# Pooling units last in the first projection, their sliding sums in the attention, their products behind it

## The diff under test

The six query units follow the keys, then come the values, and the pooling units are last (10 and 11). The sliding sums and means stand on POOL behind the last weights that it prepares ahead of the attention, so they run during it; their two work rows are the rotation's work tile and its table, which are free by then, and `upad`, `dT` and `rsm0` get other places so that nothing overlaps the attention's tiles. The pooling products on TensorE stand behind the attention, and so do the instructions of ACT and VectorE that read them. The first unit of the output projection takes its k-tiles in the order 2 to 7, 0, 1 and waits for the pooling's two tiles behind tile 7.

```diff
-        upad, ptmp = part(bf, PB, 2, UPW), part(bf, PB + 2 * UPW, 2, UPW)
-        dT = part(bf, PB + 4 * UPW, 2, T)
-        nrm0, rsm0 = part(bf, PB + 2 * T, T), part(bf, PB + 3 * T, 6, P)
+        nrm0, rsm0 = part(bf, PB + 2 * T, T), part(ssq, 0, 6, P)
+        dT, upad = part(bf, PB + 3 * T, 2, T), part(bf, PB + 5 * T, 2, UPW)
+        wsum = [v.rearrange("p a b -> p (a b)")[:, 0:UPW] for v in (rt, rope)]
...
-        S0, L0_Q, L0_POOL, L0_V = {}, range(4, 10), (2, 3), (10, 11)
+        S0, L0_Q, L0_V, L0_POOL = {}, range(2, 8), (8, 9), (10, 11)
...
             for u in range(0, first["wout", 0, 0] + 2):
                 lower(u)
-                (u == 6 to 11: window_sums, window_means, wider_sums between the units)
+            pool.wait_ge(*when(("set", "icnt"), 16))
+            pool.wait_ge(*when(("in0", "rotated"), 8))
+            for i in range(2):
+                key = ("in0", "U", L0_POOL[i])
+                pool.wait_ge(gfree[group_of(key) % 4], group_of(key) // 4 + 1)
+                window_sums(i)
+                if i:
+                    wider_sums()
+                window_means(i, 0)
+                window_means(i, 1)
+                pool.sem_inc(PH["in0", "pooled"], 1)
...
             inputs("in0", S0, L0_V, (hhi, hlo), 12, lambda n: X_CTX, h_ready=("norm0", "h"))
-            pe.wait_ge(*when(("in0", "pooled"), 1))
+            pe.wait_ge(*when(("in0", "rotated"), 8))
+            pe.wait_ge(*when(("in0", "vdone"), 2))
+            all_groups(IN0_END)
+            pair_attention()
+            pe.wait_ge(*when(("in0", "pooled"), 2))
             pe.wait_ge(*when(("set", "poolw"), 64))
             for i in range(2):
                 a, g = plan["pool", i]
+                if g % 4 == 3:
+                    pe.wait_ge(*when(("att0", "ofree"), len(PA0.use)))
                 take_group(g)
                 for t0, w in X_CTX:
                     mm = pe.matmul(G[g % 4][:, t0:t0 + w], poolw[:, i, :], dT[:, i, t0:t0 + w], start=True, stop=True)
                 aux(mm)
-            pe.wait_ge(*when(("in0", "rotated"), 8))
-            pe.wait_ge(*when(("in0", "vdone"), 2))
-            all_groups(group_of(("pool", 1)) + 1)
-            pair_attention()
             pe.wait_ge(*when(("att0", "lo"), 12))
             pe.wait_ge(*when(("att0", "ofree"), len(PA0.use)))
-            pe.wait_ge(*when(("in0", "pooldone"), 2))
             wout(0, (hhi, hlo), X_CTX)
...
             def wout(l, rhs, ranges):
-                square(("wout", l), rhs, ranges, ada_groups=ADA_WOUT0 if l == 0 else ())
+                def pooled_tiles():
+                    pe.wait_ge(*when(("in0", "pooldone"), 2))
+
+                square(("wout", l), rhs, ranges, ada_groups=ADA_WOUT0, first_order=(2, 3, 4, 5, 6, 7, 0, 1),
+                       between={7: pooled_tiles})
```

More of the change, by code:

```diff
@@ L372, in build @@
         plan_norm(0)
-        S0, L0_Q, L0_POOL, L0_V = {}, range(4, 10), (2, 3), (10, 11)
-        L0_COLS = {0: [(1024, 128)], 1: [(1152, 128)], 2: [(0, 128)], 3: [(128, 128)],
-                   10: [(1280, 128)], 11: [(1408, 128)]}
+        S0, L0_Q, L0_V, L0_POOL = {}, range(2, 8), (8, 9), (10, 11)
+        L0_COLS = {0: [(1024, 128)], 1: [(1152, 128)], 10: [(0, 128)], 11: [(128, 128)],
+                   8: [(1280, 128)], 9: [(1408, 128)]}
         for i in range(2):
@@ L385, in build @@
         plan_inputs("in0", L0_COLS, L0_V, S0, two=L0_Q, ada=ADA_IN0)
+        IN0_END = cnt["g"]
         plan_aux(("pool", 0))
@@ L981, in _ @@
             L = UPW
-            pa, pb = ptmp[:, 0], ptmp[:, 1]
+            pa, pb = wsum
             def window_sums(i):
@@ L1531, in take_group, with unit @@
                     pe.wait_ge(gfree[g % 4], g // 4)
-            def unit(key, rhi, rlo, ranges, k_tiles=KD, j=0, h_ready=None, between={}):
+            def unit(key, rhi, rlo, ranges, k_tiles=KD, j=0, h_ready=None, between={}, order=None):
                 u, r, g = plan[key]
@@ L1538, in unit @@
                     pe.wait_ge(gfree[g % 4], g // 4 + j)
-                for k in range(k_tiles):
+                order = order or tuple(range(k_tiles))
+                for k in order:
                     if h_ready is not None:
@@ L1543, in unit @@
                         o = G[g % 4][:, t0:t0 + w]
-                        pe.matmul(o, whi[:, u % 2, k], rlo[:, k, t0:t0 + w], start=k == 0, stop=False)
+                        pe.matmul(o, whi[:, u % 2, k], rlo[:, k, t0:t0 + w], start=k == order[0], stop=False)
                         pe.matmul(o, wlo[:, u % 2, k], rhi[:, k, t0:t0 + w], start=False, stop=False)
-                        mm = pe.matmul(o, whi[:, u % 2, k], rhi[:, k, t0:t0 + w], start=False, stop=k == k_tiles - 1)
-                    if k == k_tiles - 1:
+                        mm = pe.matmul(o, whi[:, u % 2, k], rhi[:, k, t0:t0 + w], start=False, stop=k == order[-1])
+                    if k == order[-1]:
                         mm.then_inc(unit_done, 1)
@@ L1839, in causal_attention, with square @@
                     pair_values(C, n - 3)
-            def square(key, rhs, ranges, k_tiles=KD, ada_groups=(), first_ready=None):
+            def square(key, rhs, ranges, k_tiles=KD, ada_groups=(), first_ready=None, first_order=None, between={}):
                 for m in range(KD):
-                    unit(key + (m,), rhs[0], rhs[1], ranges, k_tiles=k_tiles, h_ready=first_ready if m == 0 else None)
+                    unit(key + (m,), rhs[0], rhs[1], ranges, k_tiles=k_tiles, h_ready=first_ready if m == 0 else None,
+                         order=first_order if m == 0 else None, between=between if m == 0 else {})
                     if 0 < m <= len(ada_groups) and ada_groups[m - 1]:
```

## The program it belongs to

```python
a, q, k, v = split_cols(h @ w_in, (POOL_DIM, GQA_Q_DIM, GQA_KV_DIM, GQA_KV_DIM))   # 256, 768, 256, 256
q = axial_rope(rmsnorm(q, q_gain), row, col)
k = axial_rope(rmsnorm(k, k_gain), row, col)
attn = block_attention(q, [kc, k], [vc, v], scale)
out = concatenate([multiscale_pool(a, pool_w, pool_scale), attn]) @ w_out

def multiscale_pool(u, w_grp, ch_scale):      # sliding means over 2, 4, 8, 16 tokens, 64 channels each
    d = win_sum / count - ug
    return einsum("btgc,gcd->btgd", d, w_grp) * ch_scale
```

## Baseline

| | |
|---|---|
| median of three runs | 2565.95 us |
| the profiled execution's own time | 2562.09 us |
| its span | 2560.3 us |
| TensorE busy in the span | 2442.6 us (95%) |
| VectorE, ACT, POOL busy | 994.0, 850.0, 772.1 us |
| TensorE busy, 217 to 370 us (attention of the first layer) | 144.58 of 153.00 us |
| VectorE, ACT, POOL busy there | 93.86, 95.08, 0.00 us |

### Profiler output for the unedited kernel

How to read it: one execution, slowest core, us unless ns; L and a number is a source line. 1 busy time by engine, 2 the same in 40 slices (tenths; PEclk the granted TensorE clock), 3 DMA queues, 4 the chain that set the end, 5 groups by cost and what they waited for, 6 DMA issues and landing times.

```text
span 2560.3 us, 34062 instructions
## 1 busy us (share of the span) xinstructions
PE 2442.6 (95%) x13345; PEld 1917.4 (75%) x13345; DVE 994.0 (39%) x1426; ACT 850.0 (33%) x1382; POOL 772.1 (30%) x413
## 2 busy tenths in 40 slices
PE   6998999899999999799999989999999998999999
PEld 3676667688888888578666768888887755888887
DVE  4356651411122112435446542121436775523322
ACT  3234652322122122233445432222333464322321
POOL 1151001122222222132011234444453451444443
PEclk9999999899999999899989989999999998999999
DMA  7550006322212213421011123333243300333332
GB/s 260 171 166 26 2 1 214 99 62 62 66 57 66 66 56 124 142 69 52 17 19 31 42 74 96 94 97 99 83 106 83 95 2 17 93 97 99 99 95 78
DMA packets 335970, 209.76 MB, mean 82 GB/s; under 512 B 29299, under 2 KB 308444, under 8 KB 335842
## 3 DMA queue, kind: packets, MB, share of 16 engines
q1 hardware_dynamic: 332880, 201.89, 26.9%
q10 hardware_dynamic: 2898, 6.05, 0.7%
q0 software_dynamic: 64, 0.04, 0.0%
HBM read 205.82 MB, written 2.12 MB: 81 GB/s over the span
## 4 chain that ended last, share of the span: by engine, by line
PE 83%; issue 5%; DVE 5%; DMA 3%; ACT 2%; POOL 2%; SPq 0%; DVEq 0%; ACTq 0%; POOLq 0%
PE G L1544 21%; PE G L1545 21%; PE G L1546 21%; PE G L1731 5%; PE G L1759 4%; PE G L1744 4%; DMA raw<-in_l_ada_w_dram 2%; POOL wlo L873 2%; PE G L1615 1%; PE G L1582 1%; PE G L1702 1%; PE G L1777 1%; DVE ssq L2000 1%; PE G L1566 1%; DVE scr L2099 1%
## 5 line engine op out<-in xcount | busy, mean ns | idle before, releaser
L873 POOL TENSOR_TENSOR wlo<-raw,whi 128x1024 fp32r<-128x1024 f32 x282 | 679.6, 2410 | 1555.6 <-ACT whi L1059 1555.6
L1544 PE MATMUL G<-big_a,whi 128*128 128x512 f32 x2016 | 742.9, 368 | 9.6 <-POOL wlo L873 6.5
L1059 ACT ACTIVATE whi<-raw 128x1024 fp32r<-128x1024 f32 x282 | 298.9, 1060 | 1304.4 <-PE G L1546 1121.1
L1545 PE MATMUL G<-big_a,wlo 128*128 128x512 f32 x2016 | 728.6, 361 | 0.0
L1546 PE MATMUL G<-big_a,whi 128*128 128x512 f32 x2016 | 725.3, 360 | 0.0
L1544 PEld LDWEIGHTS G<-big_a,whi 128*128 128x128 f32 x2016 | 380.4, 189 | 87.9 <-issue 14.9
L1545 PEld LDWEIGHTS G<-big_a,wlo 128*128 128x128 f32 x2016 | 380.3, 189 | 63.6 <-issue 6.7
L1546 PEld LDWEIGHTS G<-big_a,whi 128*128 128x128 f32 x2016 | 379.2, 188 | 60.4
L1544 PE MATMUL G<-big_b,whi 128*128 128x512 f32 x856 | 316.0, 369 | 3.1 <-POOL wlo L873 2.3
L1545 PE MATMUL G<-big_b,wlo 128*128 128x512 f32 x856 | 315.5, 369 | 0.0
L1546 PE MATMUL G<-big_b,whi 128*128 128x512 f32 x856 | 314.3, 367 | 0.0
(11 more groups left out here) (244 smaller groups left out, 2280.1 us busy)
## 6 DMA issues: line engine op xcount, KB each, us to landing
raw<-in_l_ada_w_dram SPq DMA_DIRECT2D x96, 512.0 KB, 5.1
raw<-in_l_ffn_w_gate_dram SPq DMA_DIRECT2D x44, 512.0 KB, 3.8
raw<-in_l_ffn_w_up_dram SPq DMA_DIRECT2D x44, 512.0 KB, 3.8
raw<-in_l_ffn_w_down_dram SPq DMA_DIRECT2D x32, 512.0 KB, 4.0
raw<-in_w_up_dram SPq DMA_DIRECT2D x32, 512.0 KB, 4.0
raw<-in_w_down_dram SPq DMA_DIRECT2D x32, 512.0 KB, 3.7
raw<-in_w_in_dram SPq DMA_DIRECT2D x28, 512.0 KB, 3.8
raw<-in_l_w_in_dram SPq DMA_DIRECT2D x24, 512.0 KB, 3.9
```

What stands on the lines that cost most here:

```text
L873: pool.tensor_tensor(wlo[:, u % 2], raw[:, r % RING], whi[:, u % 2].bitcast(F32), ALU.subtract).then_inc(raw_free[r % RING], 1)
L1059: act.activation(whi[:, u % 2], raw[:, r % RING], ACT.Copy).then_inc(hi_done, 1)
L1544: pe.matmul(o, whi[:, u % 2, k], rlo[:, k, t0:t0 + w], start=k == 0, stop=False)
L1545: pe.matmul(o, wlo[:, u % 2, k], rhi[:, k, t0:t0 + w], start=False, stop=False)
```

## Timing with the edit

The kernel needs nearly the same time, 0.33% less.

The changed kernel takes 2561.02 us, the median of 16 runs (2551.93 to 2569.07), against 2569.32 us for the kernel before (16 runs, 2563.1 to 2574.91). The ratio is 0.9967 with a 95% interval from 0.9955 to 0.998: it is faster by 0.33%; the medians are 8.3 us apart, and the interval allows 5 to 12 us.

A forecast was written before the change was run, and what follows sets the result against it. The prediction took TensorE to bound the kernel on both sides of the change, leaving only the seams to win. It summed 5.8 + 2 + 1 - 0.6 - 0.5 to about 8 us, giving 2558 us, from 2550 to 2566.

The forecast's parts named there:

- The seam: Between the projection's last matmul and the attention: only one evacuation, about 1.5 us, remains, so the attention starts 5.8 us earlier.
- the push: In the projection: the transposes and the last rotation, about 2.1 us, move between the units.
- What the 4.53 us of waiting were: Ahead of the attention: TensorE's 4.53 us wait was for the pooling products' VectorE and ACT tail.
- The clock behind the seam: In the attention's first microseconds: a shorter idle stretch before them gives back about 2 us of half clock.
- The second seam: Behind the attention: products of 2.75 us fill 2.09 us idle, sticking out about 0.6 us; the clock gives 1 us back.
- The pooling's ACT and VectorE tail under six k-tiles: In the output projection's first unit: this tail hides under six k-tiles, about 6.3 us.
- POOL beside the attention: In the attention: POOL's sums, nearly 30 us, hardly slow VectorE, which mostly reads PSUM; 0.5 us allowed.
- the way to the other side: In the attention: POOL's traffic stretches VectorE's score evacuations by a third over 30 us; the kernel takes 2570 us.

## Afterwards

### Why the prediction was right in size, and where its steps were off

The main cause: the attention of the first layer starts sooner after the projection and at full clock. The idle time between the two fell from 4.53 to 1.23 us, the distance from the last projection matmul to the first score matmul from 9.27 to 1.23 us, and the attention itself from 151.46 to 147.95 us. Making TensorE wait again at this place (5.99 us idle, nothing else changed) brought the attention back to 151.76 us. The forecast was 8 us less, 2558 us; measured were 8.3 us (0.33%) less, 2561.02 us. That the two sizes agree is in part luck. At the first output unit the forecast's terms make 7.7 us, and 10.6 us were measured there: three steps gave more than forecast and one went the other way.

- **The seam, forecast 5.8 us, measured 7.7 us** (217.36 to 209.68 us). The forecast took 9.4 us from the last projection matmul to the attention, less 2.1 us by which the last rotation and the value transposes, now between the units, would push that matmul back, less 1.5 us for one evacuation. Measured were 9.27, 0.36 (from 208.09 to 208.45) and 1.23 us. The mis-sized term is the push. The steps of the projection before were not at their bare length: the traces show the conditioning products of one step at 2.87 us, where the changed kernel has 1.92, and the steps at 147.74 and 161.65 us took 13.91 and 13.72 us, where all full steps after take 13.39. These are 1.8 us which the changed kernel does not lose. The forecast read the projection's busy share as freedom from such losses.

```profile
123.92 2.87 PE L1582 MATMUL G<-raw,cs 128*32 128x512 f32 x16
```

```profile
125.22 1.92 PE L1577 MATMUL G<-raw,cs 128*32 128x512 f32 x16
```

- **What the 4.53 us of waiting were.** The forecast put the whole wait before the attention down to the pooling products' tail on VectorE and ACT. The trace of the kernel before shows VectorE at the last rotation (slowed to 2.58 us beside POOL's work on a weight tile) and at the last value copy until 214.73 us, and only then at the pooling tiles:

```profile
210.56 2.58 DVE L2082 TENSOR_TENSOR rt<-plain_b,rope 128x512 f32<-128x512 f32 x1
213.17 0.69 DVE L2084 TENSOR_TENSOR plain_b<-rt 128x512 f32<-128x512 f32 x1
213.78 0.95 DVE L2475 COPY vreg<-G 128x768 f32<-128x768 f32 x1
214.87 2.18 DVE L2483 SCALAR_TENSOR_TENSOR big_a<-G,vcol,big_a 128x768 fp32r<-128x768 f32 x2
```

With the products moved and the order of the units kept, the attention still waited 4.94 us, and the seam shrank from 9.27 to 7.11 us only. The misreading did not change the sum, because the order of the units takes the rotation and the copy out of the seam as well.

- **The clock behind the seam, forecast 2 us, measured 3.5 us.** Direction and cause held; the size was too small. In the kernel before, the clock stood at 0.50 over the attention's first 8.64 us, with TensorE busy for 6.70 of them; at 2.4 GHz that work would take half, so an estimate from this row is 3.35 us lost. In the changed kernel the filling of the pipeline (1.23 and 1.94 us idle) does not lower the clock at all. The Trainium skill, page "TensorE: Matmul & The Clock Gate", section "What's actually happening", says that the array's clock follows how busy TensorE has recently been. The traces agree: 0.50 behind 4.53 us idle and behind 5.99 us, 1.00 behind 1.23 us.

```profile
217.36:226.00 8.64, 6.70 (x20) 3.34 (x21) 2.63 (x5) 1.95 (x4) 0.00 (x0) 0.50 0.00 0
```

- **The second seam, forecast 0.4 us gained (1 us of clock less 0.6 us of products), measured 0.6 us lost.** This step failed. The products do fill the wait for the last low part, but the clock still fell, now under the products themselves: 0.53 from 360 to 363 us, and 4.54 us for what takes 2.85 us at full clock. "With TensorE kept busy I expect 1 us back" was right only in two other kernels: with the products moved alone, or with TensorE held at the first seam, they took 2.85 us and the tail was 1.7 us shorter than in the changed kernel. TensorE's work just ahead of the products does not tell the cases apart. Over the 4 us before them it was busy for 3.47 us at full clock both in the changed kernel, where the clock then fell (0.57 over the next 4 us), and in the one that was held, where it did not:

```profile
355.00:359.00 4.00, 3.47 (x25) 2.02 (x25) 1.94 (x6) 0.60 (x1) 0.00 (x0) 1.00 0.01 2
359.00:363.00 4.00, 4.00 (x7) 1.98 (x7) 2.21 (x5) 1.88 (x3) 0.00 (x0) 0.57 0.00 0
```

```profile
365.00:369.00 4.00, 3.47 (x26) 1.94 (x25) 1.94 (x5) 0.60 (x1) 0.00 (x0) 1.00 0.01 2
369.00:372.00 3.00, 3.00 (x11) 1.89 (x11) 2.28 (x5) 2.05 (x4) 0.00 (x0) 1.00 0.00 0
```

The clock fell in the three traces whose attention was at full clock from the start, and not in these two, whose attention had begun at half clock. What makes the difference stays open.
- **The pooling's ACT and VectorE tail under six k-tiles: held.** With the k-tiles in plain order TensorE waited 2.20 us and the first output unit ended 4.0 us later.
- **POOL beside the attention, forecast 0.5 us lost, measured 0.** With POOL's sliding sums left out the attention took 147.96 us against 147.95. So the way to the other side that was named, slower score evacuations, did not happen at all: they took 0.96 and 0.95 us beside POOL as before. The Trainium skill, page "SBUF — State Buffer", section "Who interferes with whom", states that a VectorE instruction with at most one SBUF input, outside the two-port modes, does not contend with GpSimd, and one with two SBUF inputs does when GpSimd reads SBUF. The traces agree: a rotation product with both operands in SBUF took 2.58 us instead of 0.68 beside POOL's low part of a weight tile, which reads SBUF, and the evacuations from PSUM were not slowed.

At the first output unit the changed kernel is thus 10.6 us ahead. The whole is ahead by 8.3 us, with an interval from 5 to 12 us that contains both the 10.6 us and the forecast's 8. The parts do not add up as independent ones: moving the products alone gave 4.0 us of the 11.0 between the projection and the first output unit (ratio of the whole 0.9983, interval 0.9968 to 0.9998), changing the order alone cost 30 us there, as TensorE waited 31.43 us for POOL's sums, and only the two together, with the sums hidden, give 11.0.

### What to carry to other kernels

Put last in a stage the units whose results the next stage does not read, so that the chain of evacuation, norm and rotation of the last needed unit runs under matmuls; then look for what else their consumers hold back, since here the order without the late products lost 30 us. When you price a gap of TensorE, add what the half clock costs behind it: 4.76 us more idle time cost 8.6 us by the end of the attention. One profile each is not enough to see 0.3% in the whole span; compare the stretch that was changed, from one instruction to another.

### What the runs showed of the hardware that was not expected

- The third block from its first norm to its second, the same instructions in all kernels, took about 331.7 us in five of the seven traces, 334.4 in one and 338.3 in another. The granted clock went with it: 0.97 over this stretch in a trace with 331.7 us, 0.96 in the one with 334.4 and 0.95 in the one with 338.3. Single runs of the changed kernel spread by 0.7%, 2551.93 to 2569.07 us; this stretch's 6.6 us would be over a third of that.
- The clock fell to 0.50 for some 3 us at the end of the attention behind gaps of at most 0.3 us, in the three traces whose attention had been at full clock throughout. Of the others, whose attention had begun at half clock, two show no such fall. But with the order of the units changed alone the attention also began at half clock, and the clock was down to 0.50 only 0.6 us after TensorE's last product (400.69 us), where the kernel before kept 1.00 through the same 2.09 us of idle time. So how the attention began is not shown to be the cause.

```profile
401.30:402.78 1.48, 0.00 (x1) 0.00 (x1) 1.28 (x3) 0.70 (x2) 0.00 (x0) 0.50 0.00 0
```

```profile
370.34:372.43 2.09, 0.00 (x1) 0.00 (x1) 1.74 (x4) 0.98 (x2) 0.00 (x0) 1.00 0.00 0
```

- POOL's work was slowed as well where it met VectorE's rotation. Its first two sums took 2.12 and 1.84 us beside one, and 1.52 and 1.51 us in the attention:

```profile
162.09 2.12 POOL L986 TENSOR_TENSOR plain_b<-plain_b 128x799 f32<-128x799 f32 x1
164.28 1.84 POOL L987 TENSOR_TENSOR plain_b<-plain_b 128x797 f32<-128x797 f32 x1
```

```profile
212.68 1.52 POOL L987 TENSOR_TENSOR rt<-plain_b 128x799 f32<-128x799 f32 x1
214.28 1.51 POOL L988 TENSOR_TENSOR rope<-rt 128x797 f32<-128x797 f32 x1
```
